# First attention, queries with 256 keys: the rests of the rounded output tiles one round later in VectorE's order

## What was changed

In VectorE's program, in the loop over rounds, the rest of a finished tile stood behind the scores of round m and the sums of round m-1 for pair m-3. It now stands there for pair m-4, and the loop runs one round longer. The instructions and their number are the same, and so are the programs of the other engines.

```diff
-            for m in range(3, len(pairs) + 3):
+            for m in range(3, len(pairs) + 4):
                 if m < len(pairs):
                     scores(m)
                 if m - 1 < len(pairs):
                     sums(m - 1)
-                if pairs[m - 3][0] == 1:
-                    k = 2 + pairs[m - 3][1] // 2
+                if m > 3 and pairs[m - 4][0] == 1:
+                    k = 2 + pairs[m - 4][1] // 2
                     rest(X1, k, mix[:, k, :], T1)
```

## What the kernel has to compute

```python
# per head, 256 queries; selected and window branches see all causal keys at this length
p_c = masked_softmax(q @ kc.T - slope * (t - centre), cmp_end <= t)
p_s = masked_softmax(q @ ks.T - slope * dist, pos <= t)
p_w = masked_softmax(q @ kw.T - slope * dist, causal)
out = g0 * (p_c @ vc) + g1 * (p_s @ vs) + g2 * (p_w @ vw)
mix = concatenate([conv_out, out])          # 256 + 768 channels
x = x + mix @ w_out
```

## Baseline

| what | value |
|---|---|
| time, median of 3 | 1654.56 us |
| the profiled execution's own time | 1655.76 us |
| its span | 1653.7 us |
| mean granted TensorE clock | 0.966 |
| TensorE matmuls busy | 1532.2 us (93%) |
| VectorE busy | 1100.0 us (67%) |
| ScalarE busy | 830.1 us (50%) |
| GpSimd busy | 325.3 us (20%) |

### One profiled run, no edit

How to read it: one execution, slowest core, us unless ns; L and a number is a source line. 1 busy time by engine, 2 the same in 40 slices (tenths; PEclk the granted TensorE clock), 3 DMA queues, 4 the chain that set the end, 5 groups by cost and what they waited for, 6 DMA issues and landing times.

```text
span 1653.7 us, 35624 instructions
## 1 busy us (share of the span) xinstructions
PE 1532.2 (93%) x14631; PEld 1456.5 (88%) x14631; DVE 1100.0 (67%) x1628; ACT 830.1 (50%) x1436; POOL 325.3 (20%) x349
## 2 busy tenths in 40 slices
PE   7878999999999968997987999999999997799998
PEld 7775899999999967876766999999999995599998
DVE  6966577657766477875567766557665579576753
ACT  5566644555444447743444544444444454664542
POOL 0603211112111132443201111111111141021100
PEclk9898899999999989999997999999999998899999
DMA  7540355564555523330002555555555541055553
GB/s 247 173 148 3 115 190 181 179 202 152 182 176 176 178 98 115 128 115 3 4 4 89 167 179 176 181 163 171 177 179 173 173 137 65 28 185 187 188 181 126
DMA packets 67697, 235.33 MB, mean 142 GB/s; under 512 B 8272, under 2 KB 11472, under 8 KB 67536
## 3 DMA queue, kind: packets, MB, share of 16 engines
q1 hardware_dynamic: 66096, 231.31, 43.0%
q10 hardware_dynamic: 1440, 1.76, 0.4%
HBM read 230.94 MB, written 1.05 MB: 140 GB/s over the span
## 4 chain that ended last, share of the span: by engine, by line
PE 78%; DVE 12%; issue 5%; ACT 3%; POOL 1%; DMA 0%; DVEq 0%; ACTq 0%; POOLq 0%
PE ps L499 76%; DVE w_lo L1909 2%; PE ps L507 1%; DVE rs L2439 1%; DVE cacc L2035 1%; DVE xraw L2283 1%; PE ps L896 1%; POOL sq L2839 0%; DVE scr L2642 0%; DVE ZZ L2407 0%; ACT sR L1449 0%; DVE sR L2138 0%; ACT w_hi L1288 0%; DVE hn L2271 0%; DVE sR L2143 0%
## 5 line engine op out<-in xcount | busy, mean ns | idle before, releaser
L1909 DVE TENSOR_TENSOR w_lo<-w_raw,w_hi 128x1024 fp32r<-128x1024 f32 x434 | 602.8, 1393 | 79.3 <-ACT w_hi L1288 79.2
L1288 ACT ACTIVATE w_hi<-w_raw 128x1024 fp32r<-128x1024 f32 x434 | 455.8, 1051 | 190.7 <-PE ps L499 182.9
L499 PE MATMUL ps<-x_hi,w_hi 128*128 128x272 f32 (+1 forms) x1800 | 521.8, 290 | 12.1 <-DVE w_lo L1909 11.9
L499 PE MATMUL ps<-x_hi,w_lo 128*128 128x272 f32 (+1 forms) x1800 | 518.2, 288 | 0.0
L499 PE MATMUL ps<-x_lo,w_hi 128*128 128x272 f32 (+1 forms) x1800 | 516.9, 287 | 0.0
L499 PEld LDWEIGHTS ps<-x_hi,w_hi 128*128 128x128 f32 x1800 | 343.1, 191 | 16.9 <-DVE w_lo L1909 12.6
L499 PEld LDWEIGHTS ps<-x_hi,w_lo 128*128 128x128 f32 x1800 | 343.0, 191 | 0.0
L499 PEld LDWEIGHTS ps<-x_lo,w_hi 128*128 128x128 f32 x1800 | 342.6, 190 | 0.3
L499 PE MATMUL ps<-f_prod_hi,w_lo 128*128 128x272 f32 (+1 forms) x880 | 251.0, 285 | 0.0
L499 PE MATMUL ps<-f_prod_hi,w_hi 128*128 128x272 f32 (+1 forms) x880 | 250.7, 285 | 0.0
L499 PE MATMUL ps<-f_prod_lo,w_hi 128*128 128x272 f32 (+1 forms) x880 | 250.2, 284 | 0.0
(11 more groups left out here) (390 smaller groups left out, 2248.5 us busy)
## 6 DMA issues: line engine op xcount, KB each, us to landing
w_raw<-w_dram SPq DMA_DIRECT2D x434, 512.0 KB, 3.4
h<-x_dram SPq DMA_DIRECT2D x4, 256.0 KB, 5.6
out_dram<-h SPq DMA_DIRECT2D x1, 1024.0 KB, 4.7
cs<-consts_dram SPq DMA_DIRECT2D x1, 704.0 KB, 7.4
cs<-consts_dram ACTq DMA_DIRECT2D x1, 552.5 KB, 3.4
cs<-consts_dram SPq DMA_DIRECT2D x1, 436.0 KB, 9.6
cs<-consts_dram SPq DMA_DIRECT2D x1, 400.0 KB, 3.1
Xc<-kcT ACTq DMA_DIRECT2D x2, 128.0 KB, 5.3
```

The lines of the kernel that those rows point to most:

```text
L499: return pe.matmul(o, lhsT, rhs, start=start, stop=stop)
L1288: act.activation(hi_at(n), raw_at(n), ACT.Copy).then_inc(s_hi, 1)
L1909: dve.tensor_tensor(lo_at(n), raw_at(n), hi_at(n).bitcast(F32), ALU.subtract).then_inc(s_lo, 1)
```

## Forecast, written ahead of the run

The prediction took VectorE's program order to bound the first attention's last rounds, with TensorE bounding most work behind. A sure 3.5 us plus 3 us at even chances made 5 us off 1654.56: 1649.5 us, range 1645.5 to 1653.0.

## On the chip

The kernel needs nearly the same time, 0.42% less.

| | before | after |
|---|---|---|
| median of 13 runs each | 1656.31 us | 1649.35 us |
| ratio, 95% interval | | 0.9958 [0.9948, 0.9968] |
| span of the profiled execution | 1653.7 us | 1646.1 us |
| mean granted TensorE clock | 0.966 | 0.971 |
| from round 8's scores on VectorE to the first matmul of the output projection | 177.72 - 147.54 = 30.18 us | 169.87 - 146.47 = 23.40 us |

The change takes 1656.31 x 0.0042 = 7.0 us off (5.3 to 8.6 by the interval). The time falls within the last four rounds of the attention, between the starting points of the fifth line: 30.18 - 23.40 = 6.78 us. Behind it nothing is lost or won (0.25 us). The other 1.07 us by which the two spans differ arose ahead of round 8, where the instructions and their order are the same.

A forecast was written before the change was run, and what follows sets the result against it.

The forecast's parts named there:

- sure part: Last rounds of the first attention's pair loop: round 11 starts at about 159.8 on VectorE, 3.5 us earlier.
- The clock: TensorE, 164 to 176 us: if the clock stays up, the TensorE-bound half takes half as long, 3 us more; even chances.
- The step that the dense work behind passes the gain on: Behind the output projection: mostly dense work bound by TensorE, which passes on the gain, 3.5 us for sure.
- The step that TensorE's hole closes: TensorE at 160 to 162 us, busy 0.37 of 2 us before: this idle time should close.
- The way to slower: Low-clock stretch comes later, over dense matmuls: its 12 us cost 6, less 3.5 gained, 1657 us; slower by over 0.3% 0.04.

## Looking back

### Why the prediction was right, and which terms were mis-sized

The forecast was 1649.5 us against 1654.56, 5 us off; measured were 1649.35 against 1656.31, 7.0 us off. The direction and the main mechanism were right; one term was missing. In what follows a rest is VectorE's subtraction `lo = x - hi` of a finished tile, and the stretch is the time from round 8's scores on VectorE to the first matmul of the output projection: 30.18 us before and 23.40 after.

**The main cause** is VectorE's program order. Two rests that waited 2.6 us each for ScalarE's rounding stood ahead of scores that TensorE had already made. With them one round later, the last round's scores start 12.31 us after round 8's instead of 15.80. These 3.49 us are half of the 6.78 us that the last four rounds became shorter. At full clock on both sides the two rests were worth about the same: the stretch took 27.86 us with the old order and extra matmuls in TensorE's idle times, and 24.41 us with both rests moved and only the third left in its old place. The forecast's sure part was 3.5 us, from the end of TensorE's last score matmuls at 159.79 against VectorE's start at 163.34. This step held within 0.1 us. Moved alone, the first of the two brought 1.51 us at round 11's scores and the second 3.04 us: they don't add up, since VectorE catches up after the first wait once the second is gone.

**The clock** was given even chances to stay up, worth 3 us if it did. In this stage it stayed up in both traces of the changed kernel, and fell to 0.50 (1.2 GHz) for about 14 us in both traces of the kernel before. With the old order and extra matmuls in TensorE's idle times the clock stayed up as well, and the same stretch took 27.86 us instead of 30.18. So the clock's fall cost about 2.3 us, not 3, and the forecast counted only half of its 3. The estimate was rough: at full clock the chain behind round 10 isn't bound by TensorE all the way, but for parts of it by GpSimd's products (TensorE waits 0.94 us for them ahead of round 10's transposes and 0.37 us between their halves). The Trainium skill, "TensorE: Matmul & The Clock Gate", section "What's actually happening", says that the clock is set by how busy TensorE has been recently; the run with the extra matmuls agrees, since only TensorE's busy time was changed in it.

**The third rest** was left out of the sum. The rest of round 8's tile had stood ahead of the last sums, and the forecast named only the two that stand ahead of scores. At the low clock this third wait (2.62 us, ending at 168.92) was hidden, since TensorE was busy without a gap from 168 to 178. At full clock it shows: put back alone in the changed kernel, it makes the way from round 10's transposes to the projection 7.76 us long instead of 6.74.

The sum by the traces is 3.5 + 2.3 + 1.0 = 6.8 us, against 6.78 us in the stretch and 7.0 us (5.3 to 8.6) in the times. The first term was read at round 11's scores in the kernels before and after; the traces between them, 30.18, 27.86, 24.41 and 23.40 us, give 3.45 us for it. The forecast's 5 us was short by 0.8 us in the clock's term (1.5 counted, 2.3 measured) and by the missing third term of 1.0 us. In a later comparison the changed kernel was 9.1 us faster (ratio 0.9945 [0.9933, 0.9957]) with nearly the same stretch, 23.64 us. What the further 2 us are stays open: outside the stretch single executions differ by more than that. In the eight traces of all kernels round 8's scores start between 144.8 and 150.0 us, and the part behind the projection's first matmul takes 1473.1 to 1480.3 us.

**The step that the dense work behind passes the gain on** held: from the projection's first matmul to the end it took 1475.98 us before and 1476.23 after. **The step that TensorE's hole closes** held only in part. Its wait ahead of round 9's transposes shrank from 1.84 to 0.43 us, but 0.94 us of 1.32 remained ahead of round 10's (0.19 and 1.18 us in a second trace). **The way to slower**, a time at half the clock that comes later over dense matmuls, didn't happen in this stage.

### What to carry to other kernels

In a software pipeline, look at what stands in each engine's program directly ahead of the work that feeds the next round: an instruction that nobody needs soon, but that waits for the youngest result of another engine, holds up all behind it. Put it one round later, and count each such place, also the ones that are hidden at present. A wait of 1.84 us in TensorE's program was followed by some 14 us at half the clock, which cost 2.3 us; so read the granted clock of the stage behind the hole along with the wait.

### What the runs showed of the hardware

The clock's answer to a hole isn't proportional to it. After 1.84 and 1.85 us of idle TensorE it was low for about 14 us, in the two traces of the kernel before, where a second hole of 1.3 us fell into the low spell. After 1.85 us, with only the second rest moved and without that second hole, it was low for about 10 us; after 2.80 us, with only the first rest moved, for 3 to 4 us. With holes of 0.43 and 0.94 us and 0.81 us of work in 162 to 164, it didn't fall.

Nor does the longest hole alone decide whether it falls. Ahead of round 8, where all these kernels are alike, the waits at about 132 to 134 us were 0.60, 0.16 and 0.40 us in the first trace of the changed kernel, and the clock then stood at 0.50 for about 3.4 us; in the second trace they were 0.59 and 0.16 us, and it stayed up. That low spell stands in six of the eight traces. What sets the length of a spell, no run isolates.

VectorE's small product of the last sums took 0.75 us in the changed kernel and 0.16 to 0.17 us in all rounds of the kernel before, and the rest behind it 1.02 us instead of 0.42. VectorE's and GpSimd's timelines of the kernel after:

```profile
163.25 0.75 DVE L2155 TENSOR_TENSOR sR<-sR,G 128x4 f32<-128x4 f32 x1
164.38 1.02 DVE L1930 TENSOR_TENSOR x_lo<-mix,x_hi 128x256 fp32r<-128x256 f32 x1 [0.38 <-ACT x_hi L1471]
```

```profile
161.83 4.47 POOL L2829 TENSOR_TENSOR sR<-sR 128x512 f32<-128x512 f32 x4 [1.80 <-DVE sR L2155]
```

Both fall into GpSimd's four products; in the kernel before, VectorE's product came ahead of GpSimd's work and met none of it. With the third rest put back alone, the product ended ahead of GpSimd's work and took 0.17 us, and a rest that fell into that work took 0.75 us. That is order and length going together; no run isolates the cause. The Trainium skill, "SBUF — State Buffer", section "Who interferes with whom", says that a VectorE instruction with two SBUF inputs contends with a GpSimd instruction that reads SBUF; these two rows agree.
